# An eight-core streaming-encoder block: the second token group's squares and sums put ahead of the first silu at the entry, and the third tile's weights released by another quarter of x

## The edit

In the first feed-forward, ACT and DVE do the squares and adds of tiles 0 to 11 of group 1 right after the work on group 0, ahead of the first silu and the first product. Tiles 12 to 15 of group 1 then come after the silu and product of j 0, where 0 to 11 stood; nothing is left behind j 1. The third group of the early cores keeps its places. PE's order is as before. GpSimd's loads from j 2 on wait for the third quarter of group 1 in place of the fourth.

```diff
@@ act(): ffn
             if entry:
                 entry_squares(0, range(16))
                 rstd(ph, 0)
+                entry_squares(1, range(12))
             for k, jgs in pairs(ph):
                 for j, g in jgs:
...
                     if entry and k == 0 and g + 1 < ng and j < 2:
-                        entry_squares(g + 1, (range(0, 12), range(12, 16))[j])
+                        entry_squares(g + 1, ((range(12, 16), range(0)) if g == 0 else (range(0, 12), range(12, 16)))[j])
                         if j == 1:
                             rstd(ph, g + 1)
@@ dve(): ffn
                 entry_adds(0, range(16))
                 for d in range(16):
                     normalise(ph, 0, d)
+                entry_adds(1, range(12))
...
                         if j < 2:
-                            entry_adds(g + 1, (range(0, 12), range(12, 16))[j])
+                            entry_adds(g + 1, ((range(12, 16), range(0)) if g == 0 else (range(0, 12), range(12, 16)))[j])
@@ pool(): ffn
                     if ph == "f1" and j == 2:
-                        POOL.wait_ge("d_x13", at("d_x13", "f1"))
+                        POOL.wait_ge("d_x12", at("d_x12", "f1"))
```

## The computation

```python
def rms_norm(x, g):
    y = xf * lax.rsqrt(jnp.mean(xf * xf, axis=-1, keepdims=True) + EPS)
    return y * g

def swiglu(x, w_gu, w_down):
    a, b = jnp.split(x @ w_gu, 2, axis=-1)
    return (jax.nn.silu(a) * b) @ w_down

# BATCH 4, SEQ 2048, D_MODEL 2048, D_FF 5632, DEPTH 1
h = x
h = h + 0.5 * swiglu(rms_norm(h, g_ffn1), w_ffn1_gu, w_ffn1_down)
# then chunked attention (8 heads) and forgetting attention (8 heads), an output projection,
# h = h + 0.5 * swiglu(rms_norm(h, g_ffn2), w_ffn2_gu, w_ffn2_down),
# h = h + sigmoid(rms_norm(h, g_ple) @ w_ple_gate) * (p @ w_ple_proj), and a last rms_norm
```

## The kernel as it stood

| | |
|---|---|
| median of 3 runs | 3379.9 us |
| the profiled execution, its own time | 3378.1 us |
| its span, the slowest core (core 3, late) | 3377.0 us |
| the other late cores (1, 5, 7) | 3373.1, 3371.3, 3371.8 us |
| the early cores (0, 2, 4, 6) | 3251.6, 3248.8, 3247.6, 3247.5 us |
| mean granted TensorE clock, every core | 0.991 to 0.993 |
| busy on core 3: PE, DVE, ACT, POOL | 97%, 32%, 17%, 8% |
| the chain that ended last: PE, DVE, DMA | 94%, 3%, 2% of the span |

### Its profile

The page is one execution under the profiler, slowest core; times in us unless marked ns, Lnnn a source line. Parts: engine busy times, 40 slices in busy tenths (PEclk is TensorE's granted clock), DMA queues, the critical chain, the costliest instruction groups (busy, mean ns, idle before and its releaser), DMA issues.

```text
span 3377.0 us, 51302 instructions; the slowest of 8 cores (3247.5 to 3377.0 us)
## 1 busy us (share of the span) xinstructions
PE 3289.0 (97%) x19909; PEld 1767.8 (52%) x19909; DVE 1087.6 (32%) x1946; ACT 561.7 (17%) x1034; POOL 273.7 (8%) x521
## 2 busy tenths in 40 slices
PE   5999999999999999999999999999999999999997
PEld 1444444444457444444444446777765666666654
DVE  5312121212265312021202064555545122122176
ACT  3000000000123000000000033555531000000043
POOL 0000000000000000000000000000001111011110
PEclk9999999999999999999999999999999999999999
DMA  6644444444357444454545434444448565556584
GB/s 160 100 75 75 78 73 81 75 77 79 65 121 188 80 75 75 75 76 79 77 77 79 75 65 91 80 81 82 83 82 157 102 104 100 100 100 106 95 144 125
DMA packets 111619, 313.66 MB, mean 93 GB/s; under 512 B 18256, under 2 KB 33552, under 8 KB 111376
## 3 DMA queue, kind: packets, MB, share of 16 engines
q0 software_dynamic: 74560, 270.70, 47.8%
q1 hardware_dynamic: 36816, 39.60, 4.0%
HBM read 569.36 MB, written 11.57 MB: 172 GB/s over the span
## 4 chain that ended last, share of the span: by engine, by line
PE 94%; DVE 3%; DMA 2%; issue 1%; ACT 1%; SPq 0%; POOL 0%; DVEq 0%; ACTq 0%; POOLq 0%
PE bank L441 50%; PE bank L464 23%; PE bank L556 6%; PE bank L548 4%; PE bank L671 2%; PE bank L696 2%; PE bank L494 2%; PE bank L504 2%; PE bank L597 2%; PE bank L573 1%; DMA W_l<-wg 1%; DVE t1acc_l L939 1%; DVE H_l L997 1%; PE bank L417 0%; DMA H_l<-xT 0%
## 5 line engine op out<-in xcount | busy, mean ns | idle before, releaser
L464 PE MATMUL bank<-A_l,W_l 128*128 128x512 bf16 (+1 forms) x4224 | 844.1, 361 | 6.8 <-DVE H_l L997 6.2
L464 PEld LDWEIGHTS bank<-A_l,W_l 128*128 128x128 bf16 x4224 | 411.3, 98 | 437.0 <-issue 19.7
L441 PE MATMUL bank<-X_l,W_l 128*128 128x512 bf16 x2816 | 617.6, 381 | 3.7 <-DVE X_l L951 2.5
L441 PE MATMUL bank<-SX_l,W_l 128*128 128x512 bf16 x2816 | 608.8, 379 | 0.0
L997 DVE SCALAR_TENSOR_TENSOR H_l<-bank,H_l 128x512 f32<-128x512 f32 (+1 forms) x576 | 372.3, 647 | 407.9 <-PE bank L464 405.2
L977 DVE TENSOR_TENSOR A_l<-bank,t1silu_l 128x512 bf16<-128x512 f32 x176 | 121.8, 692 | 1070.5 <-PE bank L441 1068.7
L441 PE MATMUL bank<-Y_l,W_l 128*128 128x384 bf16 x2816 | 459.1, 326 | 0.4 <-DVE Y_l L951 0.4
L441 PEld LDWEIGHTS bank<-X_l,W_l 128*128 128x128 bf16 x2816 | 276.4, 98 | 346.0 <-issue 17.7
L441 PEld LDWEIGHTS bank<-SX_l,W_l 128*128 128x128 bf16 x2816 | 275.5, 98 | 332.0
L441 PEld LDWEIGHTS bank<-Y_l,W_l 128*128 128x128 bf16 x2816 | 275.4, 98 | 183.2 <-issue 1.5
L774 ACT ACTIVATE t1silu_l<-bank 128x512 f32<-128x512 f32 x176 | 105.1, 597 | 1580.7 <-PE bank L441 1580.7
(11 more groups left out here) (104 smaller groups left out, 1594.3 us busy)
## 6 DMA issues: line engine op xcount, KB each, us to landing
W_l<-gu POOLq DMA_DIRECT2D x264, 512.0 KB, 5.3
W_l<-dn POOLq DMA_DIRECT2D x132, 512.0 KB, 5.5
W_l<-wi POOLq DMA_DIRECT2D x62, 512.0 KB, 6.1
H_l<-xT SPq DMA_DIRECT2D x16, 1024.0 KB, 14.2
W_l<-wg POOLq DMA_DIRECT2D x26, 576.0 KB, 6.5
W_l<-wo POOLq DMA_DIRECT2D x26, 512.0 KB, 7.1
out<-H_l SPq DMA_DIRECT2D x8, 768.0 KB, 3.7
B_l<-s_fr SPq DMA_DIRECT2D x8, 384.0 KB, 9.5
```

The source lines that it names most:

```text
L441: ins = nc.tensor.matmul(bank[b0 + half][:, 0:w], lhsT=wt[:, c * 128:(c + 1) * 128], rhs=XN[ph][:, c, a:a + w], start=c == 0, stop=c == 15)
L464: ins = nc.tensor.matmul(bk[:, 0:w], lhsT=wt[:, col:col + 128], rhs=f["a"][:, jl, a:a + w], start=jl == 0, stop=jl == nj - 1)
```

## Expected

The prediction took the late cores to set the time, bound by PE but for gaps. Less idle time, 5.5 us, plus clock, 1.5, made 7 us off about 3378 us: 3371 us, range 3366 to 3377.

## Timing with the edit

New time over old: 0.997, so close to no change.

| | before | after |
|---|---|---|
| median | 3374.66 us (11 runs) | 3368.13 us (11 runs) |
| ratio after to before | | 0.997, 95% interval 0.996 to 0.998 |
| profiled execution, its own time | 3378.1 us | 3366.1 us |
| late cores 1, 3, 5, 7 in it | 3373.1, 3377.0, 3371.3, 3371.8 us | 3365.0, 3361.6, 3364.9, 3361.9 us |
| early cores 0, 2, 4, 6 in it | 3251.6, 3248.8, 3247.6, 3247.5 us | 3241.9, 3245.5, 3242.9, 3238.0 us |

The kernel is 0.3% faster, which with so small a step is clear of the noise but far inside 2%.

What follows compares the result with a forecast made beforehand.

Steps and rivals of the forecast that it cites:

- the clock: PE after the gap before the second stat: about 2 us lost at granted clock 0.56, mostly spared, counted as 1.5 us.
- no loss later: Behind the entry: nothing gives the gain back, as PE is the bound.
- the level of the kernel before: Whole kernel before the change: a quiet level of about 3378 us, from which the gain was taken.
- the idle time saved: PE before the second stat: start at 57.0 us, not 62.5, so 5.5 us less idle and 1.3 left.
- the chain of DVE's eleven adds: Entry, DVE and ACT: adds from 43.2 to 51.9 us, table load 1.28, silu 0.6, product of j 0 about 53.1.
- ten matmuls at 0.43 us: PE behind the gap: ten matmuls at 0.43 us where 0.22 is usual, about 2 us lost.
- The weights: Weights of j 2: landing at 56.7 and 60.7 us, nearly late for PE at 59; new release some 3 us earlier.
- The fourth quarter of x: Entry loads, strongest opposing case: five early loads push it to about 66 us, giving 3384 us; expected delay 3 at most.

## Looking back

### Why the gain was what it was, and where the forecast missed

The forecast was 3371 us, within 3366 to 3377, as 7 us off a level of 3378 us. The mechanism was right: the gap of TensorE ahead of the second group's sum, the clock behind it, and no loss later. Three sizes were wrong, each so that the forecast time came out too long:

- the level of the kernel before, put at 3378 us: 11 runs have a median of 3374.66 us, 3.3 us less, and this is the largest miss. Against that level 3371 us is a gain of 3.7 us, or 0.1%, and 0.3% was measured;
- the idle time saved, put at 5.5 us by a chain of steps one after the other, two of which overlapped: it was 6.1 us;
- the clock, put at 1.5 us: it gave 2.2 us.

The time, 3368.13 us, is inside the range, but so is the time of a change that gains nothing (3374.66 us), so that alone says little for the forecast.

**The main cause** is the gap that PE had ahead of the second group's sum over partitions (the stat). Before, DVE was free from 43.2 us on, but its list held the product of the first tile of gate and up columns (j 0) first, which waits for PE until 49.0; so the sixteen adds ended at 62.3 us, and PE, through with the second tile at 55.8, stood for 6.75 us. With twelve tiles' adds ahead of that product and four right behind it the stat comes at 56.2 to 56.6 us, by core, after 0 to 0.9 us of waiting. Two parts of the change can be told apart here: the order, and the release, which lets the loads of the third tile's weights go at the third quarter of x and not at the fourth. The new order with the old release took 3367.4 us (ratio to before 0.9969, 0.9958 to 0.998), all of the gain; the new release with the old order 3376.18 us (0.9999, 0.9989 to 1.0009), none.

**The idle time saved** was put at 5.5 us. Measured from the first matmul of each late core the stat came 6.1 us earlier in the mean (6.4 on core 3, 5.5 on core 1, whose gap before was as long but came 1 us sooner). The step that failed is the chain of DVE's eleven adds to 51.9, then the load of ACT's silu table (1.28 us), then the silu (0.6 us), and only then the product of j 0 at 53.1. As written it adds up to 53.8; 53.1 comes out if the load starts when the eleventh add does. Both are too late, because ACT ran ahead of DVE by up to the three buffers of squares. It ended its twelfth square at 50.37 us, loaded the table and had the silu at 52.29, while DVE's eleventh add ran to 52.03. So the load and the silu lay under adds that DVE had to do anyway, and DVE waited only 0.35 us. The product began at 52.4, not 53.1, and the stat at 56.3, not 57.0. The Trainium skill (ScalarE: Activation LUTs, "What ACT_TABLE_LOAD costs") puts the load at about 1.28 us, which this trace agrees with, and the whole switch at about 2.66 us with a drain. Here the silu began 1.32 us after the last square had ended, at 51.69, so the trace shows no more than the load.

**The clock** was put at 1.5 us and gave 2.2, the term of the gain that was most off for its size. The reasoning (a gap of 6.75 us, then a granted clock of 0.56 for 5.5 us) was right, and shown: with the old order and the gap filled by 30 unneeded matmuls the granted clock stayed at 1.00, and 2.0 us went off this stretch with the stat no earlier. The estimate took the loss as "ten matmuls at 0.43 us", about 2 us, and most of that as saved. What it left out is the stat's own two matmuls, which lie in the slow time too: 1.84 us from their start to the next tile's, against 0.93 at full clock. The other 1.3 us are in the 192 matmuls, 42.9 against 41.6 us in the mean; on core 3 seven of them start 0.43 us apart, not ten. Together that is 1.9 to 2.4 us on each late core, and the change gave back all of it. The 0.56 is a mean over the stretch of the two levels, 1.2 and 2.4 GHz: on core 3 matmuls of 512 columns started at 64.36, 64.78, 65.21 and so on, every 0.43 us, and from 67.3 us on every 0.22. The Trainium skill (TensorE: Matmul & The Clock Gate, "Part 1: The HAM clock gate") says that the low clock is the resting state and activity releases it; the filled gap agrees with that, as nothing but PE's activity was changed there.

**The weights.** The third tile's weights (j 2, gate and up) "would be nearly late without the new release": that was right and small. They land at 56.7 and 60.7 us in the kernel before, and with the new order PE comes for them at about 57 and 60.7: with the new order and the old release one of the four late cores showed a wait, of 0.30 us. The release sent them 2.2 us earlier, where the forecast had some 3.

**The fourth quarter of x.** The fear was that the five weight loads sent early would hold it up. It didn't come: with the new release alone the time didn't move, and after the change the squares of its tiles start at 52.2 us and their adds at 53.0, both without a wait. In the kernel before the quarter was there by 49.96 us, so any delay was 2.2 us at most, and the adds hid it.

**The level.** 3378 us was read from two of the first three runs (3374.66 and 3379.9; the third took 4033.8) and one profile (3378.1). Over 11 runs the kernel before has a median of 3374.66 us and over 32 one of 3376.94, with 3371.77 as its lowest time. Three draws don't fix a level to 1 us, and the step looked for was 7 us. Taken together, 1 to 3 us of level and 1.4 us of gain at the entry (8.4, not 7) hide in one predicted time.

The traces show what moves the slowest core by some us. In the profiled execution of the kernel before, core 3 waits four times for weights of the last projection (`wg` in the kernel), 3.2 us in all:

```profile
3341.45 2.76 PE L696 MATMUL bank<-Y_l,W_l 128*128 128x384 bf16 x16 [0.69 <-DMA W_l<-wg]
3346.12 2.76 PE L696 MATMUL bank<-Y_l,W_l 128*128 128x384 bf16 x16 [1.58 <-DMA W_l<-wg]
3349.87 2.76 PE L696 MATMUL bank<-Y_l,W_l 128*128 128x384 bf16 x16 [0.67 <-DMA W_l<-wg]
3353.20 2.76 PE L696 MATMUL bank<-Y_l,W_l 128*128 128x384 bf16 x16 [0.24 <-DMA W_l<-wg]
```

The other late cores wait 0.2 to 0.7 us there and end 3.9 to 5.7 us sooner. In the profiled execution of the kernel after, core 3 has no such wait and core 1 has 2.0 us of it; with the gap filled, core 3 has 9.1 us and ends at 3379.0, the other late cores at 3366.9 to 3368.5. What makes the loads late on one core is not shown. Waits of this kind can account for the step of the slowest core (0.3% is 10 us) being larger than what the entry gave, but only the profiled executions show them. They are a reason to look at the mean of the late cores too.

Nothing of the gain was lost behind the entry: PE is the bound (98% busy), and the late cores' mean fell by 8.7 us where the entry gave 8.4.

### What to carry to other kernels

Look for an engine that idles early in a wait it doesn't need while another is going to wait for it: the place in its list decides, not its speed. When such work is moved, all of the chain has to get ahead of the result that waits for the engine at the end: with the last four of sixteen adds left behind the second tile's product 3.0 us of 8.4 remained. And check a small gain on the mean of the cores as well as on the slowest, which here carried up to 9 us of waits for weights more than 3 ms behind the change. Price a gap on TensorE with the clock behind it, all instructions in that stretch included: here 6.1 us of idle time brought 2.2 more.

### What the runs showed of the hardware

The clock doesn't always fall at the same point of a gap. In the kernel with the last four adds behind j 1 the gap was 4.11 us on all four late cores. PE alone, core 3:

```profile
58.64 2.05 PE L417 MATMUL bank<-t1acc_l,ones 128*128 128x512 f32 x2 [4.11 <-DVE t1acc_l L940]
60.48 42.19 PE L441 MATMUL bank<-X_l,W_l 128*128 128x512 bf16 x192
```

and core 7:

```profile
60.16 1.10 PE L417 MATMUL bank<-t1acc_l,ones 128*128 128x512 f32 x2 [4.11 <-DVE t1acc_l L940]
61.10 43.29 PE L441 MATMUL bank<-X_l,W_l 128*128 128x512 bf16 x192
```

From 62.5 to 68.0 us the stage table has for core 3, then for core 7 (granted clock third from the end):

```profile
62.50:68.00 5.50, 5.50 (x28) 2.48 (x26) 4.06 (x6) 2.75 (x4) 0.00 (x0) 1.00 0.33 59
62.50:68.00 5.50, 5.50 (x23) 2.24 (x21) 3.85 (x6) 2.89 (x5) 0.00 (x0) 0.81 0.52 95
```

On core 3 the stat was slow and the matmuls behind it lost 0.6 us, and the clock was back at 1.00 by 62.5; on core 7 the stat ran at full speed, and 1.7 us were lost in matmuls, with PE already at work again. From the stat to the end of the 192 matmuls the four lost 1.5 to 1.7 us against full clock, where the kernel before, with 6.75 us of gap, lost 1.9 to 2.4. Over these eight cores the price of the gap varied little, and where it showed varied: it is to be summed over the whole stretch. Why the fall comes where it does no run here tells.
